# Layer norm of the convolution: the third late projection tile begun ahead of the sums of squares, in place of eight filler products

## What was changed

`fill(4, "ln")` is gone. Tile ("xbc", 10) is begun where it stood. The sums of squares are called ahead of its row 4 and the spreading product ahead of its row 6; these were a call ahead of the tile, and a call ahead of its row 2. Nothing else differs: the banks, the weight tiles and the other engines' programs are the same.

```
@@ -1199,9 +1199,7 @@
             conv_sum(7)
             whole("xbc", 8, X=X1)
             whole("xbc", 9, X=X1)
-            fill(4, "ln")
-            sums_by_token("ln")
-            whole("xbc", 10, X=X1, between={2: lambda: spread("ln", "lnb")})
+            whole("xbc", 10, X=X1, between={4: lambda: sums_by_token("ln"), 6: lambda: spread("ln", "lnb")})
             whole("xbc", 11, X=X1)
             u = ps("sb")
             w.wait_ge(sem["acs"], 5)
```

## What the kernel has to compute

```
glu_in, z, xbc, dt_raw, gate_in = split(n @ w_in)
u = u_a * sigmoid(u_b)
u = silu(layernorm(causal_dwconv(u, cv_dw_w, cv_dw_b), cv_ln_g, cv_ln_b))
y_cv = u @ w_cv_out
xbc = silu(causal_dwconv(xbc, ssm_conv_w, ssm_conv_b))
...            # state space part (needs z, xbc, dt), mixing, then 64 experts
```

## Where the time went without the edit

| what | value |
|---|---|
| median of 3 runs | 2433.11 us (2429.81 to 2436.02) |
| the profiled execution | 2429.72 us |
| its span on the core | 2427.9 us, mean granted TensorE clock 0.978 |
| TensorE busy | 2273.4 us (94%) |
| VectorE, ScalarE, GpSimd busy | 1049.0, 730.3, 778.7 us |
| DMA | 598.76 MB, 247 GB/s in the mean, 425 GB/s in the last two fifths |

### Its profile

The page is one execution under the profiler, slowest core; times in us unless marked ns, Lnnn a source line. Parts: engine busy times, 40 slices in busy tenths (PEclk is TensorE's granted clock), DMA queues, the critical chain, the costliest instruction groups (busy, mean ns, idle before and its releaser), DMA issues.

```text
span 2427.9 us, 26233 instructions
## 1 busy us (share of the span) xinstructions
PE 2273.4 (94%) x10596; PEld 1415.0 (58%) x10596; DVE 1049.0 (43%) x1730; ACT 730.3 (30%) x1168; POOL 778.7 (32%) x489
## 2 busy tenths in 40 slices
PE   8999999999999999999999999888888888898887
PEld 6676578888887787777777873332222332332232
DVE  5566644443456999746675233111111111111112
ACT  4435643222234333557674231000000000000001
POOL 3335655554554443533336511111111110011000
PEclk9999999999999999999999999999999999999999
DMA  4231333634635243243445269999999999999996
GB/s 156 92 114 67 97 131 113 206 119 163 207 122 139 70 104 104 79 170 111 137 156 204 104 255 414 425 423 424 425 425 425 426 426 426 425 426 426 426 426 276
DMA packets 175417, 598.76 MB, mean 247 GB/s; under 512 B 18098, under 2 KB 96946, under 8 KB 149696
## 3 DMA queue, kind: packets, MB, share of 16 engines
q1 hardware_dynamic: 156000, 564.39, 59.9%
q10 hardware_dynamic: 8704, 24.22, 2.6%
q0 software_dynamic: 10592, 8.46, 1.1%
HBM read 593.19 MB, written 28.97 MB: 256 GB/s over the span
## 4 chain that ended last, share of the span: by engine, by line
PE 55%; DMA 29%; DVE 10%; ACT 3%; POOL 1%; issue 1%; SPq 0%; ACTq 0%; DVEq 0%; POOLq 0%
DMA ring<-in_w 15%; DMA arena<-in_w 12%; PE ps L857 11%; PE ps L859 11%; PE ps L858 11%; PE ps L1420 7%; DVE ps L2470 5%; PE ps L1418 2%; PE ps L1441 2%; PE ps L1101 1%; PE ps L1011 1%; PE ps L956 1%; PE ps L1077 1%; PE ps L1013 1%; PE ps L1012 1%
## 5 line engine op out<-in xcount | busy, mean ns | idle before, releaser
L2913 POOL TENSOR_TENSOR ring_r<-ring,ring_r 128x1024 fp32r<-128x1024 f32 (+2 forms) x215 | 516.2, 2408 | 651.7 <-ACT ring_r L1543 651.7
L857 PE MATMUL ps<-r,ring_r 128*128 128x512 f32 x1512 | 605.5, 400 | 3.8 <-POOL ring_r L2913 1.6
L859 PE MATMUL ps<-r,ring_r 128*128 128x512 f32 x1512 | 590.2, 390 | 0.0
L858 PE MATMUL ps<-r,ring_r 128*128 128x512 f32 x1512 | 589.9, 390 | 0.0
L1554 ACT ACTIVATE arena<-ps 128x512 f32<-128x512 f32 (+4 forms) x200 | 150.6, 761 | 1046.5 <-PE ps L1420 853.0
L1420 PE MATMUL ps<-arena 128*64 128x512 f32 x672 | 320.4, 633 | 71.3 <-DMA arena<-in_w 71.2
L1543 ACT ACTIVATE ring_r<-ring 128x1024 fp32r<-128x1024 f32 x220 | 222.8, 1015 | 350.7 <-PE ps L859 191.4
L1418 PE MATMUL ps<-arena 128*64 128x512 f32 x672 | 326.7, 635 | 0.5 <-DMA arena<-in_w 0.5
L857 PEld LDWEIGHTS ps<-r,ring_r 128*128 128x128 f32 x1512 | 282.8, 187 | 75.0 <-issue 10.0
L3018 POOL DMA_INDIRECT y_d<-arena,cbm x64 | 63.7, 995 | 810.9 <-DVE arena L2866 558.4
L858 PEld LDWEIGHTS ps<-r,ring_r 128*128 128x128 f32 x1512 | 283.1, 187 | 64.8 <-issue 6.0
(11 more groups left out here) (376 smaller groups left out, 2556.6 us busy)
## 6 DMA issues: line engine op xcount, KB each, us to landing
arena<-in_w SPq DMA_DIRECT2D x105, 2048.0 KB, 35.3
ring<-in_w SPq DMA_DIRECT2D x86, 2048.0 KB, 36.8
ring<-in_w_ada SPq DMA_DIRECT2D x12, 2048.0 KB, 7.9
ring<-in_ffn_w_in SPq DMA_DIRECT2D x22, 1024.0 KB, 7.6
ring<-in_w_in SPq DMA_DIRECT2D x40, 512.0 KB, 6.5
ring<-in_w_in SPq DMA_DIRECT2D x8, 2048.0 KB, 9.4
ring<-in_fox_w_in SPq DMA_DIRECT2D x7, 2048.0 KB, 8.5
arena<-acs_d SPq DMA_DIRECT2D x16, 512.0 KB, 3.6
```

The costliest lines, as they stand in the source:

```text
L857: e.matmul(out, wh[:, k, :], X.hi[:, k0 + k, :], start=first and k == 0, stop=False)
L858: e.matmul(out, wh[:, k, :], X.lo[:, k0 + k, :], start=False, stop=False)
L859: m = e.matmul(out, wl[:, k, :], X.hi[:, k0 + k, :], start=False, stop=last and k == nk - 1)
L2913: e.tensor_tensor(GL[t], grans[t][1], GH[t].bitcast(F32), ALU.subtract).then_inc(sem["gr_lo"], 1)
```

## Timing with the edit

About level: a run takes 0.23% more time than it did.

The changed kernel takes 2438.39 us (median of 22 runs, 2434.95 to 2442.81), the kernel before 2433.16 (22 runs, 2427.24 to 2436.24): a ratio of 1.0023, 95% interval 1.0018 to 1.0029, 5.6 us. It is slower, by less than the 0.3% up to which I had called it the same. The profiled execution took 2439.35 us.

The account below looks back on a forecast made before the run. Expert stage paced by its transfers, whose start TensorE's position in the mixer moves. −1.87 (fill) + 1.87 + 0.86 (bank wait) + 1.5 (clock) = +2.4 us, median 2435.5, range 2429.5 to 2439.5.

Parts of the forecast that it names:

- sixth step: At ("co", 3): TensorE idles 2.9 us for the bank of ("co", 0) and comes out 0.86 us behind the kernel before.
- rival (b): At ("co", 3): no wait for the bank, the load waited for GpSimd's weight tile; 1.87 us gained, 2431.2; chance 0.11.
- Rival (c): Behind the idle stretch at ("co", 3): half clock for 10.2 us, price 4.7, in all +5.6, 2438.7; chance 0.07.
- First step: At the fill ahead of the sums: without it TensorE has 1.87 us less to do, −1.87.
- Second step: At the sums: twelve products now stand ahead, so they start 0.86 us later; squares and additions cannot hold them.
- Third step: On VectorE: the whole chain, square root to gating, moves by 0.86 us; time from the sums to `spread` is kept.
- Fourth step: At ("xbc", 10) and the weight tiles: what is needed earlier is ready, no later tile's copy becomes late; price nothing.
- Fifth step: At the pair: it begins 1.87 us earlier, normed rows come 0.86 later, 2.0 us of room remain; price nothing.
- Seventh step: Behind the idle stretch at ("co", 3): half clock for 3.40 us, taken as +1.5 us, bounds 0 and 4.7.
- rival (a): At ("co", 3): the idle stretch comes but the clock stays at 2.4 GHz; +0.86, 2434.0; chance 0.27.
- my forecast's own case: At ("co", 3): wait of 2.9 us for the bank, then half clock; +2.4 us, 2435.5; chance 0.53.

Follow-up runs that it names:

- bank experiment: Changed kernel with ("co", 3) in the bank of "sc" and ("co", 5) in that of ("co", 0): 2432.7 us, ratio 1.0001.
- three columns from PSUM: Changed kernel with VectorE's four three-column bias instructions reading their operand from PSUM, not SBUF: 2433.37 us, ratio 1.0008.
- both edits: Changed kernel with ("co", 3) and ("co", 5) in other banks and VectorE's three-column instructions reading from PSUM: 2432.06 us, ratio 0.9998.
- TensorE held back: Changed kernel with six fp32 filler products (2.8 us) added ahead of the pair: 2433.4 us, ratio 1.0003.
- scans behind the diagonal: Kernel before without the fill, with VectorE's four scans moved behind the diagonal: 2438.31 us, ratio 1.0022.

## Looking back

### Why the prediction was right or wrong

The kind of change was right: less than 0.3%, on the slow side, and for the reason in the sixth step. TensorE runs into the bank of ("co", 0), gives back the fill's time and comes out behind. The bank experiment shows the wait, and rival (b) is refuted by it. The size was off: I had +2.4, measured are +5.2 on the medians, +5.6 by the ratio. The range held it. Rival (c) had nearly the measured number, 2438.7, but by luck: it wanted 10.2 us of half clock behind a gap of 2.9, and what came was 4.7 us of half clock behind a gap of 5.0, with two held instructions and a late square that no rival had. By steps:

- First step (fill, −1.87): right; it shows when the wait is taken away (ruler −1.96 and −2.30).
- Second step (sums 0.86 later): 0.75 to 0.78 where no square is late, 1.08 to 1.11 where one is. I wrote that the squares could not hold the sums, with 2.1 us to spare; a single held addition used these up. Mis-sized by 0.2, and it costs more through the clock.
- Third step (the chain moves as one): right as far as VectorE's own work goes. Where the clock halves behind the sums, spread and with it the chain move 1.47 more (in the profile of the change). I looked for half clock in one place only.
- **Fourth step, the one that failed**: "none of them becomes late", price nothing. They became early against VectorE's chain, by 2.7 us, and that had the price: three weight tiles in one go on GpSimd, two instructions of VectorE held, 2.32 us. With those instructions off that path the idle stretch was 2.71 us and the ruler +0.63, against my 2.9 and +0.86.
- Fifth step (pair, nothing): right; it never waited.
- Seventh step (half clock, +1.5): right that it comes, 2.23 here, because the idle stretch was 5.0 us and not 2.9. After 2.71 us (three columns from PSUM) it did not come, which fits rival (a), so my forecast's own case, a gap of 2.9 with half clock, is the one that no run showed. Two errors partly made up for each other: the half clock that I priced at the short gap stood in for the held instructions that I had at nothing. That the forecast came as near as it did is in part luck.

The profiled execution shows +7.06 between the rulers and +9.6 in the span, the medians +5.2 to +5.6. Of the 2.5 us that lie outside the rulers, 1.6 are between the second ruler and the first expert product, where the other kernels scatter by as much. Part is the execution that was profiled: from the first expert product to the end of the span the kernel before took 973.6 us there, the others 973.8 to 977.1 without any relation to the edits, and its own time was 3.4 us under the median of its first three runs, as I had noted. Part may be that the held addition and the half clock behind the sums (1.5 us and 0.3) come in some executions only; both profiles of the changed kernel have them, and so have those with both edits and with TensorE held back, while three others with the same order up to there do not. How often they come in a kernel was not measured. In the other kernels, too, ruler and ratio differ by up to 2.2 us.

The port itself: two engines hold each other on SBUF. The Trainium skill, SBUF — State Buffer, section on the two separate sides, says that VectorE and GpSimd share a pair of ports as an exclusive lock, taken by a VectorE instruction in a two-port mode or with two SBUF inputs (these against a GpSimd instruction that reads SBUF), and held for the whole instruction. The traces agree that one engine stops the other: 1.04 and 1.72 us instead of 0.22 beside GpSimd's tiles from SBUF, the second ending with GpSimd's run, and 0.21 once the operand came from PSUM. That GpSimd's own tile took 6.2 us instead of 2.4 beside VectorE's additions goes further than one instruction: 3.8 us are more than any single instruction of VectorE took there (0.68 an addition, 3.46 all four scans). Which of the page's two conditions the three-column instruction meets, no run here tells.

### What to carry to other kernels

An engine that gets ahead does not only wait later; it frees buffers earlier, and what that starts can hold an engine on the path. When filler or slack is taken out, list who is released earlier and what that work shares with an engine on the path, not only who might be late. Before filling a gap, ask which release ends the next wait: here one bank given to another reader was worth more than the reordering, and six filler products in the right place took back most of its loss.

### What the runs showed of the hardware that I had not expected

- A VectorE instruction over three columns took 1.0 to 1.7 us instead of 0.22 when GpSimd was in a run of 128x1024 subtractions in SBUF; with its operand in PSUM it took 0.21 beside the same run.
- The diagonal took 2.85 us where a GpSimd tile had begun 0.03 us ahead of it, and 0.69 where it began 0.71 us ahead of the tile. But the order of the starts does not decide by itself who is held: among the squares GpSimd's tile began 0.64 us ahead of VectorE's addition both in the kernel before and in the changed one (985.88 and 986.52, 985.56 and 986.20), and once GpSimd took 6.20 us and the addition 0.68, once GpSimd 2.97 and the addition 2.88.
- Sixteen records of one-column products (1.92 us) behind 0.15 to 0.17 us of idle were followed by half clock in four executions (the changed kernel twice, the one with both edits and the one with TensorE held back); 1.84 us of them without idle were not, in four others; behind 0.68 and 0.69 us of idle (the scans behind the diagonal, only the fill taken out) the six products after them still ran at full clock. So the idle time alone does not tell it, and what does is open.
